# Weight conversions moved: w_down beside the out projection and in every second gate/up group, gate/up conversions dropped

### What does this kernel compute?

```python
h = rms_norm(x, ln_mix_pre)
proj = jnp.einsum("bsd,de->bse", h, w_in)            # 2048 -> 4096
gate_b, gate_c, u, v = jnp.split(proj, 4 parts of 1024)
y_conv = rms_norm per head(gate_b * short_conv_causal(gate_c * u, conv_w))
pooled = multiscale_pool_causal(v)                   # windows 2, 4, 8, 16
y_pool = rms_norm per group(pooled @ pool_w) * pool_scale
mix_out = jnp.einsum("bse,ed->bsd", concat(y_conv, y_pool), w_out)   # 2048 -> 2048
x = x + rms_norm(mix_out, ln_mix_post)
hf = rms_norm(x, ln_ffn_pre)
g  = jnp.einsum("bsd,df->bsf", hf, w_gate)           # 2048 -> 5632
up = jnp.einsum("bsd,df->bsf", hf, w_up)             # 2048 -> 5632
ff = jnp.einsum("bsf,fd->bsd", jax.nn.silu(g) * up, w_down)          # 5632 -> 2048
x = x + rms_norm(ff, ln_ffn_post)
```

### Which lines change?

The first six gate/up units are no longer converted in the first down projection, and the second pair loads them as float32 with a cast, like the others. The 32 conversions of w_down, one in each of the first 32 fast groups of the first pair before, now stand as follows: 12 in the out projection of the even tile (steps 4 to 15), and 20 in the fast groups (0, 1, 2 and then every second one to 36).

```diff
-    gu_bf = nc.dram_tensor("gu_bf", [2 * STD_P, 128, 4096], BF16, kind="Internal").ap()
...
             elif st[0] == "gu":
-                if st[2] and st[1] < 2 * STD_P:
-                    src = gu_bf[st[1]]
-                    reads = [("gb", st[1])]
-                else:
-                    src = w_gu_d[st[1]]
+                src = w_gu_d[st[1]]
...
-        def conv_gu(u):
-            convert(gu_bf[u].rearrange("p (a b) -> p a b", b=2048), w_gu_d[u].rearrange("p (a b) -> p a b", b=2048),
-                    ("gb", u))
...
                 if i == 4:
                     for n in range(4):
                         load_x(to, n, 1)
+                if p == 0 and i >= 4:
+                    conv_dn((i - 4) // 4, (i - 4) % 4)
             acc = out_tile(0, side_e)
...
             def side_g(n):
-                if p == 0 and n < 32:
-                    conv_dn(n // 4, n % 4)
+                if p == 0 and (n % 2 == 0 or n == 1):
+                    m = 12 + (0 if n == 0 else 1 + n // 2)
+                    conv_dn(m // 4, m % 4)
...
-                if c2 < 2 * STD_P:
-                    conv_gu(c2)
                 if c2 == 2:
                     nx["acc"][1] = Acc(KC, 3, 1)
```

### Where does the old version spend its time?

One profiled execution on the slowest core, in us unless ns is written; L12 is line 12 of the kernel. 1 busy time (PEld: TensorE's weight loads), 2 busy tenths in 40 slices (PEclk: granted clock), 3 DMA queues, 4 the chain that ended last, 5 costly groups with the idle time before them and its releaser, 6 DMA issues.

```text
span 2545.1 us, 31660 instructions; the slowest of 8 cores (2529.3 to 2545.1 us)
## 1 busy us (share of the span) xinstructions
PE 2431.2 (96%) x11318; PEld 1101.8 (43%) x11546; DVE 1084.8 (43%) x1643; ACT 641.6 (25%) x1184; POOL 164.3 (6%) x312
## 2 busy tenths in 40 slices
PE   5999999999999999879999999999999999999995
PEld 1444444444444444334444444444444444444442
DVE  5445537445444442134235553574455454300213
ACT  2233334122222222131113333431222222111110
POOL 0000000000000001000000000000000000000000
PEclk9999999999999999989999999999999999999998
DMA  9879468999999987988864634655444444344762
GB/s 219 149 106 144 129 214 179 179 139 139 139 139 139 138 115 197 233 224 299 286 142 100 166 82 168 223 207 116 85 94 87 83 87 94 110 153 153 265 235 95
DMA packets 75193, 397.58 MB, mean 156 GB/s; under 512 B 8288, under 2 KB 10592, under 8 KB 45408
## 3 DMA queue, kind: packets, MB, share of 16 engines
q0 software_dynamic: 44800, 303.06, 58.0%
q1 hardware_dynamic: 30240, 92.50, 10.9%
HBM read 526.60 MB, written 71.30 MB: 235 GB/s over the span
## 4 chain that ended last, share of the span: by engine, by line
PE 84%; DMA 11%; DVE 2%; issue 2%; ACT 0%; SPq 0%; DVEq 0%; ACTq 0%; POOLq 0%
PE bank L419 81%; DMA unit<-wst_gu 6%; DMA tt<-xt 5%; DVE XG L454 1%; PE bank L428 1%; DVE unit L451 1%; PE bank L411 1%; PE bank L845 1%; PE bank L459 0%; DMA unit<-wst_in 0%; DMA F<-xt 0%; PE bank L541 0%; ACT tt L448 0%; DVE XG L451 0%; DVE F L454 0%
## 5 line engine op out<-in xcount | busy, mean ns | idle before, releaser
L419 PE MATMUL bank<-XG,unit 128*128 128x512 bf16 x7544 | 1674.8, 379 | 22.8 <-DVE unit L451 10.9
L419 PEld LDWEIGHTS bank<-XG,unit 128*128 128x128 bf16 x7696 | 752.3, 98 | 929.5 <-issue 29.2
L419 PE MATMUL bank<-F,unit 128*128 128x512 bf16 x3009 | 669.6, 381 | 21.1 <-ACT XG L445 17.6
L419 PEld LDWEIGHTS bank<-F,unit 128*128 128x128 bf16 x3072 | 301.5, 98 | 383.3 <-issue 23.4
L451 DVE TENSOR_TENSOR tt<-tt 128x512 f32<-128x512 f32 (+1 forms) x150 | 103.5, 692 | 544.6 <-ACT tt L448 541.8
L445 ACT ACTIVATE tt<-bank 128x512 f32<-128x512 f32 x228 | 136.3, 598 | 489.4 <-PE bank L419 489.3
L451 DVE TENSOR_TENSOR unit<-unit 128x1024 bf16<-128x1024 bf16 x304 | 196.4, 687 | 95.6 <-DMA unit<-wst_gu 85.3
L451 DVE TENSOR_TENSOR bank<-bank,tt 128x512 f32<-128x512 f32 x152 | 106.3, 699 | 294.8 <-PE bank L419 294.8
L448 ACT ACTIVATE tt<-bank 128x512 bf16<-128x512 f32 (+1 forms) x160 | 95.1, 596 | 505.4 <-PE bank L419 483.3
L451 DVE TENSOR_TENSOR F<-bank,tt 128x512 bf16<-128x512 f32 x138 | 95.2, 691 | 107.7 <-PE bank L419 87.1
L994 ACT ACTIVATE tt<-bank 128x512 f32<-128x512 f32 x114 | 68.1, 598 | 170.3 <-DVE bank L451 127.3
(11 more groups left out here) (68 smaller groups left out, 853.5 us busy)
## 6 DMA issues: line engine op xcount, KB each, us to landing
unit<-wst_gu POOLq DMA_DIRECT2D x88, 1024.0 KB, 11.7
unit<-wd_bf POOLq DMA_DIRECT2D x64, 1024.0 KB, 7.4
unit<-wst_in POOLq DMA_DIRECT2D x32, 1024.0 KB, 11.2
unit<-wo_bf POOLq DMA_DIRECT2D x32, 1024.0 KB, 6.4
unit<-wd_bf POOLq DMA_DIRECT2D x32, 768.0 KB, 6.9
wd_bf<-wst_dn POOLq DMA_DIRECT2D x32, 704.0 KB, 27.7
tt<-xt SPq DMA_DIRECT2D x64, 256.0 KB, 11.1
F<-x1d SPq DMA_DIRECT2D x32, 512.0 KB, 11.8
```

Source lines behind the costliest of these rows:

```text
L419: inst = e.matmul(out, lhsT=pairs[n][0], rhs=pairs[n][1], start=(start and n == 0), stop=(stop and n == nk - 1), skip_group_check=lax)
```

### What were the times without the change?

| | |
|---|---|
| time, 3 runs | 2542.54, 2694.56, 2891.46 us |
| the profiled execution's own time | 2546.85 us |
| its span, slowest core | 2545.1 us |
| spans of the 8 cores | 2529.3 to 2545.1 us |
| granted clock of the cores | 0.985 to 0.989 |
| TensorE busy | 2431.2 us (96%) |
| VectorE, ScalarE busy | 1084.8, 641.6 us |
| GpSimd's DMA queue | 303.06 MB, 58.0% of 16 engines' span |
| device memory read, written | 526.60, 71.30 MB |

### What was expected?

The prediction took TensorE to bound the kernel, so that the change could only win back its gaps and lost clock in the first half. Sum: 2545 - 30 - 8 + 20 = 2527 us, range 2495 to 2568.

### What happened to the run time?

The edit hardly moved the run time (+0.46%).

The changed kernel is slightly slower: the ratio of its time to the time of the kernel before is 1.0046, with a 95% interval of 1.0028 to 1.0064. Its median over six runs is 2556.95 us and its fastest run 2555.25 us; the fastest run of the kernel before, over six runs too, took 2542.54 us. The one slow run after (2701.05 us, with the four cores of one die at a granted clock of 0.923 to 0.928) and the three slow ones before (2694.56, 2800.78 and 2891.46 us) are left out of the ratio, and so the medians of the two kernels can't be compared.

What follows compares the result with a forecast made beforehand.

Steps and rivals of the forecast that it cites:

- the third, the loss beside the first out projection: First out projection: 12 added w_down conversions overfill DMA by some 43 us; TensorE loses 20 us at the standard gate/up groups.
- the gate/up conversions slowed the down projection: First down projection: six conversions delay x chunks and ScalarE's evacuations, and lower TensorE's clock; dropping them wins 30 us.
- fewer conversions among the fast groups: Fast groups, first pair: 12 w_down conversions leave, so TensorE's 9.9 us of waits for VectorE's sums mostly go; 8 us won.
- float32 weights in the second pair cost next to nothing: Second half: first gate/up weights are read as float32 again, where DMA is free enough; cost 0 to 3 us.
- the price of a conversion and the room for it: First out projection: one conversion costs some 6.5 us of DMA, 12 cost 78 us; 28 plus 6 us are free.
- the weight buffers loaded ahead hide about half: After the first out projection: of some 43 us too many, buffers hide about half, so TensorE loses 20 us.
- where it would show: The 20 us loss from the added conversions was placed at the standard gate/up groups.
- The rival, waits at the head of the queue: Set up after the result, no chance given: w_out's loads wait on GpSimd's queue behind semaphore-bound conversions; without that, about 2515 us.
- My slower case: Conversion queue holds back out and gate/up weights the whole 43 us, clock falls, x chunks stay late: about 2590 us.

### Why was the prediction wrong?

The prediction was 2527 us, 0.7% faster, with a range of 2495 to 2568 us. The time, 2556.95 us, is inside the range, but it went the other way: the ratio is 1.0046 (1.0028 to 1.0064). Two of the three terms and their mechanisms held; the third, the loss beside the first out projection, was too small by more than half, because a step of its mechanism was wrong.

**The main cause of the outcome** is that the twelve w_down conversions placed beside the first out projection are more DMA work than that stage had room for, and TensorE paid for the rest: the stage from the first out projection to the end of the even standard products took 205.54 us in place of 157.12, +48.4. This took away the 28.5 us won in the down projection and the 13.4 us won in the fast groups, and 6.5 us more. With the gate/up conversions dropped and the w_down conversions left where they had been, the kernel took 0.9883 of the time before (0.9868 to 0.9899). That was on another chip, where the kernel before took 2551 us or more; two variants of the changed kernel, one with more semaphores for the conversions and one with the twelve spread over both tiles' out projections, came to 1.0010 and 1.0001 there. So loss and gains nearly cancel, and the small loss that is left need not be the same on every chip; the changed kernel itself was not run on that one.

**Right: the gate/up conversions slowed the down projection.** I gave 30 us for them; the stage went from 333.00 to 304.54 us, 28.5. The path is the one I gave: conversions delay chunks of x (11.1 us to land before, 6.3 after), ScalarE squares them as they land and so evacuates late, TensorE finds no free bank (17.6 and 6.3 us), and its granted clock falls to a mean of 0.89 from 1080 to 1160 us. The size was read from the slowest core; on the other cores the stage took 320.6 to 333.2 us before and 304.5 after, so their gain is 16 to 29 us. Dropping these conversions alone gave 306.78 us for this stage, with no wait for ScalarE left.

**Right: fewer conversions among the fast groups.** I gave 8 us; the stage became 13.4 us shorter on the slowest core (6 to 14 us from core to core), as waits for VectorE's sums of weights went from 9.9 to 1.0 us; where the other 4.5 us went is open.

**Right: float32 weights in the second pair cost next to nothing**, 0.8 us for the whole second half.

**Right: the price of a conversion and the room for it.** I had 6.5 us of DMA time for each, read from the difference of the fast groups with and without one, and 34 us free. Cut at the same instructions, the stage's DMA time went from 0.76 x 157.12 = 119.4 to 0.97 x 205.54 = 199.4 us, which is 80 us for twelve, 6.7 each; and 0.24 x 157.12 = 38 us had been free. The share of that stage isn't the same in every execution: with only the gate/up conversions dropped it was 0.81 on the slowest core, by which a conversion costs 6.0 us and 30 us are free. What is too much for the stage is 199.4 less 157.1, some 42 us, either way. By the Trainium skill, "DMA: Bandwidth & Descriptors", section "Specifications", the limit of a core at device memory is about 358 GB/s; a conversion reads 1.44 MB and writes 0.72 MB, which makes an estimate of 6.0 us, near the 6.0 to 6.7 that the traces give. Whether device memory or the DMA engines are the limit was not tried.

**Wrong: "the weight buffers loaded ahead hide about half".** This is the step that failed. Of the 43 us that didn't fit, I put 20 on TensorE. It lost 48.4: 37.6 us of waits for w_out, a wait of 2.7 us for ScalarE, and about 8 us of clock. The clock is read from the same stretch: between and after waits of 2.7, 12.8, 11.3 and 11.8 us the granted clock averaged 0.81 of full speed (2.4 GHz) from 358.85 to 464.46 us, and 266 products took 65.33 us of busy time, where 255 at full clock took 54.82 just before. So the buffers hid next to nothing: some 42 us were too much, and the waits alone are 40.3. My reading of this is that their lead was not free to spend. In the kernel before, TensorE entered the odd standard products with short waits for gate/up weights (start, us, what, and in brackets the wait ahead of it):

```profile
464.82 13.97 PE L419 MATMUL bank<-XG,unit 128*128 128x512 bf16 x63 [0.55 <-DMA unit<-wst_gu]
479.61 13.97 PE L419 MATMUL bank<-XG,unit 128*128 128x512 bf16 x62 [0.81 <-DMA unit<-wst_gu]
493.96 17.47 PE L419 MATMUL bank<-XG,unit 128*128 128x512 bf16 x79 [0.38 <-DMA unit<-wst_gu]
```

So the weights came just in time already when this stage ended: the lead was part of how the old stage kept its time. The work added here came out nearly in full, less what the engines had idle.

**Wrong: where it would show.** I put the loss at the standard gate/up products; TensorE waited in the out projection. With the twelve conversions spread evenly over both tiles' out projections, half of it did move to the gate/up weights (19.7 us, and 17.7 for w_out), and the stage took 206.51 us. There the place of the wait followed the order of the transfers, and its size didn't.

**The rival, waits at the head of the queue, fell.** GpSimd's queue stood 54.1 us behind conversions that waited for a semaphore. With 24 semaphores in place of 4 it stood there no more, and the stage took 206.75 us. With six conversions instead of twelve the stage took 159.07 us, and some 15 us more came back later through stores that held up the next norm (11 of waits, 4 of clock). What stays open is how much could be won if w_out's loads passed the conversions ahead of them. With those loads on SyncE's queue the stage took 186.8 us, but the conversions started 86 us earlier as well, and there TensorE lost 29.7 us where the DMA time in the stage was only 14.8 us above the old length of the stage.

**My slower case** named this mechanism, the whole 43 us on TensorE with a fall of the clock behind it, at 2590 us; it needed the chunks of x to stay late as well. The first half of it came true alone, though not by waits at the head of the queue.

### What carries over to other kernels?

Before transfers are moved into a stage, add up the DMA time between two points at which the buffers are equally full, and compare it with the idle DMA time between them: here 80 us against 38, and TensorE lost 48.4. Count buffers that are loaded ahead as slack only if they are still full where the stretch ends; short waits for weights there (0.55, 0.81 and 0.38 us here) are a sign that they are not. And when one change has two independent parts, price each alone: here one part by itself gave a ratio of 0.9883, and the other took all of it away.

### What was not expected of the hardware?

A semaphore wait at the head of GpSimd's queue, 54.1 us in seven pieces with weight loads standing behind it, cost no time that shows: taken away, they left the stage at 206.75 us against 205.54. The DMA engines were full throughout (a share of 1.00 from 337 to 397 us). Taking the w_out loads off that queue had a side effect larger than the one I looked for: the conversions left on it had nothing to pace them and started 86 us earlier (231 in place of 317 us), which filled the idle DMA time at the end of the input projection and raised the share there from 0.57 to 1.00. The next stage was 18.7 us shorter; how much of that is due to the earlier start, and how much to the other queue, was not separated.
